# A two-layer encoder in one launch: who adds the last squares, where one weight block lies, and in which order the second weight pair of a feed-forward phase is begun

### What is the reference?

```python
def rmsnorm(x, g):
    return x * lax.rsqrt(jnp.mean(x * x, axis=-1, keepdims=True) + EPS) * g

def half_ffn(x, g, w_gu, w_down):                 # hidden 2816
    gate, up = jnp.split(rmsnorm(x, g) @ w_gu, 2, axis=-1)
    return x + FFN_RESIDUAL * ((jax.nn.silu(gate) * up) @ w_down)

for l in range(DEPTH):                            # DEPTH = 2
    x = half_ffn(x, ffn1_norm[l], ffn1_w_gu[l], ffn1_w_down[l])
    x = x + attention_heads(rmsnorm(x, mix_norm[l]) @ w_in[l]) @ w_out[l]
    x = half_ffn(x, ffn2_norm[l], ffn2_w_gu[l], ffn2_w_down[l])
y = rmsnorm(x, final_norm)
```

### What does the change do?

Three things are changed. (1) In the norm ahead of a layer's second feed-forward half, POOL adds only the first five squares into `sqacc`; ACT writes the last three into `up`, `gate` and `sq`, and TensorE adds all four tiles in PSUM, with 12 more small matrix products. (2) Block A21 of pair 0 lies in slot 4 in place of slot 1, which it shared with S1. (3) In an opening, pair 1 is begun P1, P2, P5, so the product A12, which needs no token sums, comes before S1. In the second half's opening ACT and DVE make A11 ahead of the last group of token sums; this group is itself divided, its first sum ahead of A12 and S1, and the other three behind S4.

The diff, with the moved parts in full:

```diff
@@ -70,6 +70,7 @@
 OUT_LO_ORDER = (0, 1, 2, 4, 3, 5, 6, 7)
 FIRST_PIECE = 3
 QUARTER = T // 4
+OPENING = ("A11", "A12", "S1", "S4", "S2")
 
 
 def phase_job(p, j):
@@ -146,7 +147,7 @@
     for p in range(2 * PHASES):
         order += first_units(p)
         if opens(p):
-            order += [("up", p, 1, role) for role in ("A11", "S1", "A12", "S4", "S2")]
+            order += [("up", p, 1, role) for role in OPENING]
             order += [("up", p, n, role) for n, role in ((1, "S3"), (2, "A11"), (1, "A22"), (2, "A12"), (2, "S1"), (2, "S2"))]
         else:
             order += [("up", p, n, role) for n, role in ((0, "S3"), (1, "A11"), (0, "A22"), (1, "A12"), (1, "S1"), (1, "S2"))]
@@ -166,7 +167,7 @@
     for p in range(2 * PHASES):
         if opens(p):
             order += [("up", p, 0, role) for role in ("A11", "A21", "A12", "A22")]
-        order += [("up", p, int(opens(p)), role) for role in ("A11", "S1", "A12", "S4", "S2")]
+        order += [("up", p, int(opens(p)), role) for role in (OPENING if opens(p) else ("A11", "S1", "A12", "S4", "S2"))]
         for n in range(int(opens(p)), PAIR_N - 1):
             order += [("up", p, n + d, role) for d, role in ((1, "A11"), (0, "S3"), (1, "S1"), (0, "A22"), (1, "A12"), (1, "S4"), (1, "S2"))]
         last = PAIR_N - 1
@@ -180,7 +181,7 @@
 
     if unit[0] == "up":
         n, role = unit[2:]
-        return ({"A11": 0, "A21": 1, "S1": 1, "A12": 2, "S4": 3, "S2": 4 + n % 2, "S3": 6 + n % 2, "A22": 8 + n % 2}[role],)
+        return ({"A11": 0, "A21": 4, "S1": 1, "A12": 2, "S4": 3, "S2": 4 + n % 2, "S3": 6 + n % 2, "A22": 8 + n % 2}[role],)
     if unit[0] == "down":
         u = unit[2]
         if u == DOWN_UNITS - 1:
@@ -578,6 +579,9 @@
         WHOLE_BANKS = (X_OF[0], Y_OF[0], Z_OF[0], Z_OF[1])
         SQUARES = (sqacc[:, :], sq[:, :], early[:, 0, :], early[:, 1, :], gate[:, :])
 
+        LATE_SQUARES = (up[:, :], gate[:, :], sq[:, :])
+        BY_POOL = KD - len(LATE_SQUARES)
+
         S_BANKS, T_BANKS = (0, 1, 2), (4, 5)
 
         def query_weights(h):
@@ -805,6 +809,11 @@
                     act.wait_ge(norm_summed, nth(norm_summed, l, k + 1))
                     nc.scalar.activation(sqacc[:, :], x[:, m, :], ACT.Square).then_inc(sq_sum, 1)
                     return
+                if k == N_WIN and j >= BY_POOL:
+                    if j == KD - 1:
+                        act.wait_ge(sq_sum, nth(sq_sum, l, k * KD + BY_POOL))
+                    nc.scalar.activation(LATE_SQUARES[j - BY_POOL], x[:, m, :], ACT.Square).then_inc(sq_one, 1)
+                    return
                 if j >= 2:
                     act.wait_ge(sq_sum, nth(sq_sum, l, k * KD + j))
                 nc.scalar.activation(sq[:, :], x[:, m, :], ACT.Square).then_inc(sq_one, 1)
@@ -840,12 +849,12 @@
                 count_whole()
                 bulk_hi(l, 0, 0, t1_made, t1_hi_set)
                 make_hi(l, ("up", p, 1, "A11"))
-                make_hi(l, ("up", p, 1, "S1"))
                 for j in range(4):
                     first_square(j)
+                make_hi(l, ("up", p, 1, "A12"))
+                make_hi(l, ("up", p, 1, "S1"))
                 park(l, p, WHOLE_BANKS)
                 bulk_hi(l, 0, 1, t2_made, t2_hi_set)
-                make_hi(l, ("up", p, 1, "A12"))
                 copy_s1(l, p, 1, 0, True)
                 make_hi(l, ("up", p, 1, "S4"))
                 make_hi(l, ("up", p, 1, "S2"))
@@ -885,16 +894,18 @@
                     act.sem_inc(s, 1)
 
             def up_open(l, p):
+                make_hi(l, ("up", p, 1, "A11"))
                 if p == PHASES:
                     group_hi(l, 2, t1_made, 0, t1_hi_set)
-                make_hi(l, ("up", p, 1, "A11"))
+                make_hi(l, ("up", p, 1, "A12"))
+                make_hi(l, ("up", p, 1, "S1"))
+                park(l, p, WHOLE_BANKS)
+                count_whole()
+                make_hi(l, ("up", p, 1, "S4"))
                 if p == PHASES:
                     group_hi(l, 2, t2_made, 1, t2_hi_set)
                     group_hi(l, 2, t4_made, slice(2, 4), t34_hi_set)
-                for role in ("S1", "A12", "S4", "S2"):
-                    make_hi(l, ("up", p, 1, role))
-                park(l, p, WHOLE_BANKS)
-                count_whole()
+                make_hi(l, ("up", p, 1, "S2"))
                 if not opens_all(l, p):
                     root(l, N_UP2 if p else N_UP1)
                 copy_s1(l, p, 1, 0)
@@ -1228,7 +1239,7 @@
 
             def norm(l, k):
 
-                for j in range(1, KD - int(l == DEPTH - 1 and k == N_UP2)):
+                for j in range(1, BY_POOL if k == N_WIN else KD - int(l == DEPTH - 1 and k == N_UP2)):
                     pool.wait_ge(sq_one, nth(sq_one, l, k * (KD - 1) + j))
                     pool.wait_ge(sq_sum, nth(sq_sum, l, k * KD + j))
                     nc.gpsimd.tensor_tensor(sqacc[:, :], sqacc[:, :], sq[:, :], ALU.add).then_inc(sq_sum, 1)
@@ -1370,6 +1381,7 @@
                 dve.wait_ge(t1_hi_set, nth(t1_hi_set, l, count))
                 sums_lo(0, every, t1_set, KD // 2)
                 make_lo(l, ("up", p, 1, "A11"))
+                make_lo(l, ("up", p, 1, "A12"))
                 make_lo(l, ("up", p, 1, "S1"))
                 dve.wait_ge(t3_made, nth(t3_made, l, count))
                 nc.vector.tensor_tensor(t_sum[:, 1, :, :], t_sum[:, 2, :, :], b_first[:, :, 0:HALF], ALU.add).then_inc(t2_made, KD // 2)
@@ -1378,7 +1390,6 @@
                     k = KD // 2 + kk
                     nc.vector.scalar_tensor_tensor(t_sum[:, 3, kk, :], x[:, k, 0:HALF], gain0[:, k:k + 1], t_sum[:, 1, kk, :],
                                                    ALU.mult, ALU.subtract).then_inc(t4_made, 1)
-                make_lo(l, ("up", p, 1, "A12"))
                 make_lo(l, ("up", p, 1, "S4"))
                 make_lo(l, ("up", p, 1, "S2"))
                 dve.wait_ge(t4_made, nth(t4_made, l, count))
@@ -1387,13 +1398,19 @@
 
             every_tile = range(KD // 2)
 
-            def group_sums(l, group):
+            def group_first_sum(l, group):
+
+                first, last = GROUPS_OF_SUMS[group]
+                tiles, count, size = slice(first, last + 1), t_count(1, last), last + 1 - first
+                dve.wait_ge(b_set, nth(b_set, l, count))
+                nc.vector.tensor_tensor(t_sum[:, 0, tiles, :], b_first[:, tiles, HALF:T], b_first[:, tiles, 0:HALF], ALU.subtract).then_inc(t1_made, size)
+
+            def group_other_sums(l, group):
 
                 first, last = GROUPS_OF_SUMS[group]
                 tiles, count, size = slice(first, last + 1), t_count(1, last), last + 1 - first
                 columns = gains[:, l, G_FFN2:G_FFN2 + KD]
                 dve.wait_ge(b_set, nth(b_set, l, count))
-                nc.vector.tensor_tensor(t_sum[:, 0, tiles, :], b_first[:, tiles, HALF:T], b_first[:, tiles, 0:HALF], ALU.subtract).then_inc(t1_made, size)
                 for kk in range(first, last + 1):
                     k = KD // 2 + kk
                     nc.vector.scalar_tensor_tensor(t_sum[:, 2, kk, :], x[:, k, HALF:T], columns[:, k:k + 1], b_first[:, kk, HALF:T],
@@ -1428,12 +1445,21 @@
                 dve.sem_inc(gate_scaled, 2)
                 if opens_all(l, p):
                     open_all(l, p)
-                begin = [("up", p, 1, role) for role in ("A11", "S1", "A12", "S4", "S2")]
-                for i, unit in enumerate(begin):
-                    if not opens_all(l, p):
-                        make_lo(l, unit)
-                    if p == PHASES and i in (0, 1, 3):
-                        group_lo(l, 2, min(i, 2))
+                if not opens_all(l, p):
+                    make_lo(l, ("up", p, 1, "A11"))
+                    if p == PHASES:
+                        group_first_sum(l, 2)
+                    make_lo(l, ("up", p, 1, "A12"))
+                    make_lo(l, ("up", p, 1, "S1"))
+                    if p == PHASES:
+                        group_lo(l, 2, 0)
+                    make_lo(l, ("up", p, 1, "S4"))
+                    if p == PHASES:
+                        group_other_sums(l, 2)
+                        group_lo(l, 2, 1)
+                    make_lo(l, ("up", p, 1, "S2"))
+                    if p == PHASES:
+                        group_lo(l, 2, 2)
                 third_sum(l, p, 1)
                 if opens_all(l, p):
                     dve.wait_ge(t34_hi_set, nth(t34_hi_set, l, t_count(0, KD // 2 - 1)))
@@ -1720,7 +1746,8 @@
                     nc.vector.scalar_tensor_tensor(halves(x[:, m, :]), pair(out_pair(j)), 1.0, halves(x[:, m, :]), ALU.mult, ALU.add).then_inc(result_read, 1)
                     dve.wait_ge(result_read, nth(result_read, l, J_OUT + j + 1))
                     if j in (2, 4):
-                        group_sums(l, j // 4)
+                        group_first_sum(l, j // 4)
+                        group_other_sums(l, j // 4)
                     if m < KD // 2 - 1:
                         output_gained_lo(l, m)
```

(17 more changed lines are left out.)

### Where does the old version spend its time?

The page is one execution under the profiler, slowest core; times in us unless marked ns, Lnnn a source line. Parts: engine busy times, 40 slices in busy tenths (PEclk is TensorE's granted clock), DMA queues, the critical chain, the costliest instruction groups (busy, mean ns, idle before and its releaser), DMA issues.

```text
span 2082.3 us, 42762 instructions
## 1 busy us (share of the span) xinstructions
PE 2029.8 (97%) x15934; PEld 1940.8 (93%) x15934; DVE 1463.7 (70%) x2559; ACT 975.6 (47%) x2050; POOL 566.5 (27%) x473
## 2 busy tenths in 40 slices
PE   7999999999999999999999999999999999999997
PEld 6999999997679999999999999999967789999997
DVE  7974995554766995697789659855456589848963
ACT  6651553324654653354465335532245456515542
POOL 2410440212333340232144024213032334203411
PEclk9999999999999999999999999999999999999998
DMA  3233224432001224223322422335310012332241
GB/s 140 102 142 102 102 98 147 159 131 89 1 22 40 93 101 152 72 101 140 104 82 101 152 77 96 141 113 202 110 37 2 31 42 102 131 122 92 97 146 64
DMA packets 58874, 206.96 MB, mean 99 GB/s; under 512 B 6808, under 2 KB 8728, under 8 KB 58200
## 3 DMA queue, kind: packets, MB, share of 16 engines
q1 hardware_dynamic: 51840, 186.80, 25.7%
q10 hardware_dynamic: 6884, 18.10, 2.3%
HBM read 198.06 MB, written 7.41 MB: 99 GB/s over the span
## 4 chain that ended last, share of the span: by engine, by line
PE 86%; DVE 8%; issue 3%; ACT 2%; DMA 0%; POOL 0%; ACTq 0%; POOLq 0%; DVEq 0%
PE banks L1791 40%; PE banks L1767 35%; PE banks L2064 2%; PE banks L2040 2%; DVE w_lo L1278 1%; PE banks L2132 1%; PE banks L2168 1%; PE banks L2100 1%; PE banks L2051 1%; PE banks L2047 1%; ACT w_hi L729 1%; DVE nmx L1610 1%; DVE v_lo L1278 1%; PE banks L2098 1%; DVE xg_lo L1281 1%
## 5 line engine op out<-in xcount | busy, mean ns | idle before, releaser
L1278 DVE SCALAR_TENSOR_TENSOR w_lo<-raw,w_hi 128x512 fp32r<-128x512 f32 (+2 forms) x306 | 340.8, 1117 | 182.3 <-ACT w_hi L729 181.8
L729 ACT ACTIVATE w_hi<-raw 128x512 fp32r<-128x512 f32 (+2 forms) x306 | 222.8, 733 | 292.3 <-PE banks L1767 258.2
L1791 PE MATMUL banks<-xg_hi,w_hi 128*128 128x272 f32 x1008 | 292.8, 290 | 16.9 <-DVE w_lo L1278 16.9
L1204 POOL TENSOR_TENSOR w_sum<-raw 128x512 f32<-128x512 f32 x84 | 117.9, 1404 | 658.2 <-PE banks L1791 339.8
L1791 PE MATMUL banks<-xg_hi,w_lo 128*128 128x272 f32 x1008 | 294.0, 292 | 0.0
L1791 PE MATMUL banks<-xg_lo,w_hi 128*128 128x272 f32 x1008 | 292.5, 290 | 0.0
L1791 PEld LDWEIGHTS banks<-xg_hi,w_hi 128*128 128x128 f32 x1008 | 191.6, 190 | 18.7 <-DVE w_lo L1278 13.7
L1791 PE MATMUL banks<-t_hi,v_hi 128*128 128x272 f32 x672 | 194.6, 290 | 2.3 <-DVE up L1468 2.3
L1791 PE MATMUL banks<-t_hi,w_hi 128*128 128x272 f32 x672 | 195.3, 291 | 1.3 <-DVE w_lo L1278 1.2
L1791 PE MATMUL banks<-t_hi,w_lo 128*128 128x272 f32 x672 | 195.4, 291 | 0.0
L1791 PE MATMUL banks<-t_lo,w_hi 128*128 128x272 f32 x672 | 194.6, 290 | 0.0
(11 more groups left out here) (240 smaller groups left out, 5330.4 us busy)
## 6 DMA issues: line engine op xcount, KB each, us to landing
raw<-w_stream SPq DMA_DIRECT2D x352, 512.0 KB, 3.7
mla_quv<-w_mla ACTq DMA_DIRECT2D x2, 2048.0 KB, 13.3
bias<-bias_in ACTq DMA_DIRECT2D x2, 1698.5 KB, 8.0
x<-x_in ACTq DMA_DIRECT2D x4, 272.0 KB, 7.0
x<-x_in SPq DMA_DIRECT2D x4, 272.0 KB, 7.3
av_out<-vt ACTq DMA_DIRECT2D x2, 544.0 KB, 2.8
ak_out<-ak ACTq DMA_DIRECT2D x2, 544.0 KB, 4.3
ckv_out<-ckv ACTq DMA_DIRECT2D x2, 544.0 KB, 3.4
```

The lines of the kernel that those rows point to most:

```text
L729: nc.scalar.activation(hi, from_, ACT.Copy).then_inc(hi_split, 1)
L1204: done = nc.gpsimd.tensor_tensor(total, a21, a22, ALU.add)
L1278: nc.vector.scalar_tensor_tensor(lo, from_, 1.0, hi.bitcast(f32), ALU.mult, ALU.subtract).then_inc(lo_split, 1)
L1791: done = mm(banks[:, bank, 0:HALF], w[:, wk], v[k], start=fresh and k == 0 and step == 0, stop=k == KD // 2 - 1 and step == 2, skip_group_ ...
```

### How fast was the old version?

| | before |
|---|---|
| median of 3 runs | 2082.86 us |
| the profiled execution's own time | 2084.09 us |
| its span | 2082.3 us |
| PE busy | 2029.8 us (97%) |
| DVE busy | 1463.7 us (70%) |
| ACT busy | 975.6 us (47%) |
| POOL busy | 566.5 us (27%) |
| mean granted TensorE clock | 0.992 of full speed |

### What happened to the run time?

Run time stayed within half a per cent, up by 0.38%.

The changed kernel took 2090.57 us, the median of 7 runs (2087.80 to 2094.33), against 2082.21 us for the kernel before (7 runs, 2079.97 to 2083.59). The ratio is 1.0038, with a 95% interval of 1.0029 to 1.0047: it is 8 us slower. The profiled execution of the changed kernel is the slowest of its runs (2094.33 us, span 2092.5 us), and that of the kernel before took 2084.09 us, so the two traces differ by 10.2 us, two more than the medians do.

A forecast was written before the change was run, and what follows sets the result against it. TensorE was taken to set the time nearly everywhere, but DVE's chain in the openings. From 2082.9 us, 6.6 us for two openings and 0.5 us for the first were taken off: 2075.8 us, range 2071.5 to 2079.8 us.

The forecast's parts named there:

- The wait that was to go: Second opening of layer 1: TensorE's 4.62 us wait for A11 of pair 1, behind the last token sums, would go.
- POOL makes its weight sums earlier: Openings: POOL, freed of three squares, sums weights earlier; DVE's token sums lose some 2 us and perhaps another 1 us of contention.
- a gain of 0.5 us: First opening: may gain 0.5 us, as P2 no longer waits behind token sums.
- A12's late release may hold DVE for 1 us: Pair 1 in an opening: DVE may wait 1 us for A12's late release, set against the gains.
- the hoped-for 6.6 us: Two openings together: pair 2 starts about 3.3 us earlier in each, 6.6 us in all.
- the forecast gain of 3.3 us an opening: Each of two openings: pair 2 starts about 3.3 us earlier, as DVE's chain gets shorter.
- Gains of 2, 1 and 1 us: DVE's chain in an opening: 2 us and 1 us less contention in token sums, about 1 us less waiting for ACT.
- the growth from 1.30 to 3 us: Start of pair 2: the wait for DVE's remainder of A11 grows from 1.30 us to about 3 us.
- the bound of 1.2 us: Squares in an opening: three more tiles on TensorE cost at most 3 x 0.41 us, inside the time DVE sets.
- The other side: Openings: DVE stands still for A12 and S1, POOL slows input remainders, added squares lose 1 us each; 2085 us, slower 0.04.

### Why was the prediction wrong?

The forecast was 2075.8 us (2071.5 to 2079.8), faster by 0.3%; the kernel became 0.38% slower. An opening is the start of a feed-forward half: pair 0 computed whole with four blocks of weights (A21 is one of them), then the sums of squares, then the products of pair 1. Point by point:

**The wait that was to go went.** In the kernel before, the second opening of layer 1 waited 4.62 us for A11 of pair 1, behind the last token sums. In the changed kernel A11's product follows the squares without a wait. This step was right.

**"POOL makes its weight sums earlier", booked as a gain of 2 us and 1 us an opening, is the main cause of the loss.** The forecast took contention away from the token sums and did not ask what POOL would run into instead. The gain came: the last group's sums took 0.72 and 0.91 us where they had taken 1.81 and 2.96. But the contention had only moved, to a place ahead of the squares. With A21 in slot 4, slot 1 for S1 is free long before the whole pair has used A21; with three squares fewer, POOL is also done in time. Its three sums now run beside DVE's remainders of input or token sums, and those stand ahead of A21's remainder in DVE's program. Three token-sum remainders took 4.79 us, against 1.52 us with POOL idle; three input remainders in the first opening took 5.28 us against 2.18. TensorE waited 3.55, 2.17 and 2.18 us for A21 in three openings (the first, for which the forecast had a gain of 0.5 us, ended 5.6 us later in the trace), and granted clock 0.57 was read in the 4 us around the end of the last of these waits. With A21 back in slot 1 and all else as changed, those waits went and the kernel took 2085.6 us, a ratio of 1.0014 to the kernel before instead of 1.0038. That is 5 of the 8 us. The slot alone, put into the kernel before, made the same wait in the first opening (3.35 us), though its time, 2084.2 us, could not be told from the kernel before. In the second-half openings the slot needs the relieved POOL to do harm: with all squares on POOL and slot 4 kept, the wait for A21 was gone there.

The Trainium skill, GPSIMD Engine Reference, Specifications, says that GpSimd shares its SBUF interfaces with VectorE and contends with Vector instructions that have two SBUF inputs. Every slowed instruction here reads two SBUF tiles, and the traces agree: 1.5 to 1.8 us for one that takes 0.4 to 0.8 us otherwise.

**"A12's late release may hold DVE for 1 us" was sized wrongly, and what it did to the sums was left out.** In the changed kernel it measured 4.67 us. DVE did A11's remainder and the first sum, and then stood still for A12, whose slot is used until the end of the whole pair, with three token sums of about 2.7 us still to do. They then ran behind S4, ACT waited for them, ACT's table load and root came behind that, and only then its copy of P5. This is where the hoped-for 6.6 us went. From the first product on the squares to P2 of pair 2 the two second-half openings took 22.1 and 22.8 us before and 22.4 and 22.4 us after. With the three sums put back ahead of A12 and nothing else altered they took 18.5 us each, 3.6 and 4.3 less than before the change: the forecast gain of 3.3 us an opening was there to be had, with DVE's work in another order. That kernel took 2085.5 us, a ratio of 1.0010, still with the waits for A21. The idle time itself is in part a result of the late whole pair: with A21 back in slot 1 DVE stood still for 1.31 us only, near the forecast 1 us, and P3 waited 4.55 us all the same. So what costs is the place of the three sums, behind A12 and S4; that is shown with A21 in slot 4, and argued for slot 1.

**The sum of the terms did not give the figure used.** Gains of 2, 1 and 1 us less the 1 us for A12 are 3.0 us an opening, and the wait of 4.62 us that goes less the growth from 1.30 to 3 us is 2.9; the forecast went on with 3.3. This is small beside the rest.

**A step was missing: P3 (the product of S4) right behind P5 (the product of S1).** Both use the same bank, and P3 may start only when ACT has copied P5's result. Before, P2 (the product of A12) stood between them. The forecast had no term for it; it was 3.75 us in each second-half opening. It was a symptom and no cause by itself: with ACT's copies put earlier P3 waited 0.5 us, TensorE then waited 1.5 us ahead of P6 and 3.2 us ahead of pair 2, and the kernel took 2096.8 us.

**The clock had no term.** In the changed kernel's trace one wait of 4.6 us was replaced with two, of 2.2 and 3.75 us, and each had a slow stretch behind it: granted clock 0.57 in the 4 us at the first, and 0.50 for 6 us behind the second, in which TensorE issued 26 matmuls where a stretch at 1.00 had 50. In the kernel before, the stretch behind its one wait has 0.58 over 4 us.

```profile
1708.00:1712.00 4.00, 3.87 (x19) 3.88 (x20) 3.48 (x7) 3.98 (x10) 0.00 (x0) 0.58 0.01 2
```

With the sums back ahead of A12, 12 us from the squares on stayed at 1.00. A wait of 2.2 us did not always cost clock: with ACT's copies put earlier, 1.00 was granted behind both such waits. The Trainium skill, TensorE: Matmul & The Clock Gate, Part 1, describes the clock as throttled by default and released by activity, at one of two levels; the rows at 0.50 and 1.00 agree with the two levels.

**The squares on TensorE cost what the rows gave, and little.** The three added tiles begin 0.24 us apart, 0.7 us an opening, below the bound of 1.2 us.

**The other side was named, with the wrong weight.** The forecast's strongest way to the slower side said that DVE would stand still for A12 and that POOL's earlier sums would slow the input remainders, for 2085 us, under a chance of 0.04 for slower. Both happened, and the measured 2090.6 us lie beyond even that; the lost clock and P3's place are not in it.

What stays open: a kernel with A21 in slot 1 and the three sums ahead of A12 was not tried, nor one with slot 4 and POOL's sums held back until A21's remainder is made. The gains of the two edits that were tried apart need not add: with A21 back in slot 1, POOL's sums run beside DVE again where the first token sum is made (1.81 us, not 0.72). Some stretches at the lower clock also fall outside the openings, in different places from trace to trace, 3 us in some traces and nothing in others, and the traces alone don't say which of them belong to an edit. Sums of openings therefore rank the kernels only roughly: the kernel with all squares on POOL sums to 5.4 us less than the changed one in its trace, lost 3.1 us of that outside the openings, and took 2092.5 us against 2090.6.

### What carries over to other kernels?

When an engine is freed early, ask what it starts then and what runs beside it. Three POOL sums had slowed DVE in the kernel before too, but a shared slot, and in the second halves POOL's own squares, had held them back until DVE had nearly done the remainders for the whole pair. Let loose earlier, they fell on work ahead of those remainders, on the path to TensorE, and made it 2.4 to 3.2 times slower. When an operand is made in program order, place the work that waits for nothing ahead of the work whose buffer comes free late; the gain lay there, not in TensorE's order. And a wait that is named for one instruction (the copy of P5) may be only the place where a late chain shows: move that instruction alone, and the wait moves on.

### What did the runs show of the hardware?

Contention of POOL and DVE had about the size that the forecast took from its rows (3.3 us against 2 and 1 us), in another place: three of DVE's two-input instructions took 4.79 us where they took 1.52 with POOL idle, while POOL's, the partners, took 1.29 to 1.30 us each, and its later ones in that opening 1.27 to 1.66. So the cost fell on DVE alone in that stretch. In the first opening, with the slot alone changed, both sides lost: DVE's three took 5.08 us against 2.18, and two of POOL's three took 1.53 and 1.55 us.
